# Order of the exponentials, evacuations and combinations in the attention stage of a hybrid decoder layer

### What does this kernel compute?

```python
# A: differential attention, 4 heads, two softmaxes a head, causal
sc = einsum("bqhcd,bkhcd->bhcqk", qblk, k) * scale     # c = 0, 1
p  = softmax(where(causal, sc, -inf), axis=-1)
pd = p[:, :, 0] - lam * p[:, :, 1]
a  = rms_norm(einsum("bhqk,bkhd->bqhd", pd, v), subln_g) * silu(ga)
# B: causal conv and gated linear recurrence (RG-LRU)
# C: dilated sliding-window attention, 4 heads; three (window, dilation) branches,
#    merged by their denominators, which is one softmax with a count per key
y  = concat([a, b, c], axis=-1) @ w_out
out = x + rms_norm(y, ln_post)
```

### What was edited?

ScalarE: in each slot both exponentials of unit u stand one behind the other; then come the evacuation of a projection half (if there is one) and all evacuations of the transposes of unit u-1. Before, the first part's evacuation (and the projection half) stood between the two exponentials. VectorE: `combine(u)` stands right behind `max_scores(u)`; norm, gating, the output's norm and the sample group's operations come after it. Before, they stood between the two. TensorE: a branch that was never taken (`PAIRED_FROM` is 0) is removed.

```diff
@@ scalar engine, slot loop
             for u in range(NSLOT):
                 if u < NU:
-                    exps(u, 0)
+                    for c in range(2):
+                        exps(u, c)
                 if u - 1 in Y_HALF_AT:
                     y_take(*Y_HALF_AT[u - 1])
                 if 1 <= u <= NU:
-                    pt_evac(u - 1, 0)
-                if u < NU:
-                    exps(u, 1)
-                if 1 <= u <= NU and len(parts_of(u - 1)) == 2:
-                    pt_evac(u - 1, 1)
+                    for c in parts_of(u - 1):
+                        pt_evac(u - 1, c)
                 if 2 <= u < NU + 2:
                     core_evac(u - 2)
@@ vector engine, slot loop
                 if u < NU:
                     max_scores(u)
+                    combine(u)
                 r = round_at(u, 7)
                 if r is not None:
                     root_squares(r)
...
                 sample_last(u - SAMPLE_AT)
-                if u < NU:
-                    combine(u)
@@ tensor engine, scores
-                if u < PAIRED_FROM:
-                    for c in range(2):
-                        score_free(pe, u, c)
-                        for k0 in range(0, w, 512):
-                            chunk(c, k0)
-                else:
-                    for c in range(2):
-                        score_free(pe, u, c)
-                    for k0 in range(0, w, 512):
-                        for c in range(2):
-                            chunk(c, k0)
+                for c in range(2):
+                    score_free(pe, u, c)
+                for k0 in range(0, w, 512):
+                    for c in range(2):
+                        chunk(c, k0)
```

More of the change, by code:

```diff
@@ L130 @@
 PER_SLOT = 4
-PAIRED_FROM = 0
 SAMPLE_AT = 9
```

### What does the profiler show before the change?

How to read it: one execution, slowest core, us unless ns; L and a number is a source line. 1 busy time by engine, 2 the same in 40 slices (tenths; PEclk the granted TensorE clock), 3 DMA queues, 4 the chain that set the end, 5 groups by cost and what they waited for, 6 DMA issues and landing times.

```text
span 844.4 us, 11681 instructions
## 1 busy us (share of the span) xinstructions
PE 718.7 (85%) x4312; PEld 569.0 (67%) x4312; DVE 457.1 (54%) x836; ACT 372.6 (44%) x801; POOL 304.4 (36%) x223
## 2 busy tenths in 40 slices
PE   4699989979999898996996688778888799899584
PEld 4599978858887676775773366557666677467463
DVE  5646674445676858788464443353355444543510
ACT  6513321303256263452531545643556565665631
POOL 4132456536444456375374233021002021312321
PEclk9699999979999999898997678778889999899787
DMA  8644667678868677776357612000000101261202
GB/s 234 218 116 126 188 222 236 202 280 262 257 220 283 204 235 220 258 245 224 100 175 278 122 50 69 32 14 1 1 0 19 46 1 63 87 4 40 87 26 75
DMA packets 80657, 116.48 MB, mean 138 GB/s; under 512 B 13655, under 2 KB 59143, under 8 KB 80602
## 3 DMA queue, kind: packets, MB, share of 16 engines
q0 software_dynamic: 18432, 67.12, 24.6%
q1 hardware_dynamic: 62170, 48.63, 20.5%
HBM read 105.10 MB, written 10.66 MB: 137 GB/s over the span
## 4 chain that ended last, share of the span: by engine, by line
PE 56%; DVE 13%; issue 9%; ACT 9%; DMA 7%; POOL 5%; POOLq 0%; SPq 0%; ACTq 0%; DVEq 0%
PE ps L1861 7%; PE ps L1821 7%; PE ps L1799 6%; PE ps L1801 5%; PE ps L1800 5%; DMA kbuf<-in_cache_a_k,index 5%; PE ps L1893 4%; PE ps L1894 3%; PE ps L1895 3%; PE ps L1849 3%; ACT E L1050 3%; PE ps L1774 3%; DVE kbuf L1261 3%; DVE sc L1262 2%; ACT PT L1061 1%
## 5 line engine op out<-in xcount | busy, mean ns | idle before, releaser
L1799 PE MATMUL ps<-xh,wh 128*128 128x344 f32 x576 | 204.9, 356 | 18.2 <-DVE passing L1240 15.3
L1800 PE MATMUL ps<-xl,wh 128*128 128x344 f32 x576 | 187.4, 325 | 0.0
L1801 PE MATMUL ps<-xh,wl 128*128 128x344 f32 x576 | 187.3, 325 | 0.0
L1799 PEld LDWEIGHTS ps<-xh,wh 128*128 128x128 f32 x576 | 111.5, 194 | 46.2 <-issue 25.9
L739 POOL DMA_INDIRECT kbuf<-in_cache_a_k,index x64 | 73.2, 1143 | 124.8 <-DVE sc L1262 119.1
L1800 PEld LDWEIGHTS ps<-xl,wh 128*128 128x128 f32 x576 | 112.1, 195 | 3.8 <-issue 3.8
L1801 PEld LDWEIGHTS ps<-xh,wl 128*128 128x128 f32 x576 | 111.4, 193 | 0.0
L1261 DVE TENSOR_TENSOR kbuf<-kbuf,qrep 128x1024 f32<-128x1024 f32 x64 | 81.4, 1273 | 52.4 <-DMA kbuf<-in_cache_a_k,index 52.3
L1050 ACT ACTIVATE E<-ps,negmax 128x1024 f32<-128x1024 f32 (+7 forms) x96 | 71.2, 742 | 78.0 <-DVE negmax L1448 77.9
L747 POOL DMA_INDIRECT vbuf<-in_cache_a_v,index x64 | 68.4, 1069 | 74.1 <-PE ps L1774 62.0
L732 POOL TENSOR_TENSOR wl<-wraw,wh 128x1024 fp32r<-128x1024 f32 x24 | 61.2, 2548 | 68.2 <-ACT wh L855 68.1
(11 more groups left out here) (259 smaller groups left out, 1174.9 us busy)
## 6 DMA issues: line engine op xcount, KB each, us to landing
wraw<-in_w_in SPq DMA_DIRECT2D x24, 512.0 KB, 6.1
xraw<-in_x_prompt SPq DMA_DIRECT2D x8, 512.0 KB, 5.8
wo_raw<-in_w_out SPq DMA_DIRECT2D x8, 512.0 KB, 7.8
x_res<-in_x_prompt SPq DMA_DIRECT2D x8, 512.0 KB
out<-y_sb SPq DMA_DIRECT2D x8, 512.0 KB, 3.1
kc<-in_cache_c_k SPq DMA_DIRECT2D x24, 128.0 KB, 5.2
vc<-in_cache_c_v SPq DMA_DIRECT2D x24, 128.0 KB, 4.8
gate_d<-passing SPq DMA_DIRECT2D x4, 516.0 KB, 5.2
```

Source lines behind the costliest of these rows:

```text
L1799: pe.matmul(pr, wh[t % 2][:, kt, :], xh[:, kt, cols], start=(kt == 0), stop=False)
L1800: pe.matmul(pr, wh[t % 2][:, kt, :], xl[:, kt, cols], start=False, stop=False)
L1801: ins = pe.matmul(pr, wl[t % 3][:, kt, :], xh[:, kt, cols], start=False, stop=(kt == KT - 1))
```

### How fast was the old version?

| | |
|---|---|
| Runs | 845.66, 853.26, 852.83 us; median 852.83 |
| Profiled execution | 846.2 us; its span, first to last instruction, 844.4 us |
| Mean granted TensorE clock | 0.899 of full speed |
| TensorE busy with matmuls | 718.7 us, 85% |
| VectorE, ScalarE, GpSimd busy | 457.1, 372.6, 304.4 us |

### Faster or slower?

New time over old: 0.944, so faster.

The changed kernel takes 806.25 us (median; 795.02 to 810.39, four runs), the kernel before in the same comparison 849.25 us (842.88 to 853.26, four runs). The ratio is 0.944, with an interval of 0.937 to 0.951: 5.6% faster. The forecast was 813 us.

A forecast was written before the change was run, and what follows sets the result against it. The attention stage was taken as bound by TensorE's work plus its holes. About 30 us of holes and 9 us of clock took the profiled 846.2 us to 807; scaled by 0.8% to the median, 813 us, range 793 to 842.

The forecast's parts named there:

- the forecast case: Attention stage: holes close and some clock comes back; 813 us, own range 803 to 822, chance 0.60.
- Holes: TensorE's waits in the attention stage: 29.8 us net would go, all terms summed without the clock.
- The table load: ScalarE, slot 8: the exponential's table load after a square root, 1.28 us, would leave 0.9 us of the score wait.
- Late evacuations: ScalarE, last four rounds: evacuations behind the second exponential make L1871 and L1091 later; 3.5 us lost.
- the early rounds: TensorE's L1871 and L1849 would no longer wait for part evacuations behind the second exponential: 1.5 us won.
- The combination: VectorE: combining right behind the minima would end three waits before the transposes, 7.5 us.
- Norm, gating and output norm at nothing: VectorE: this work between combination and next minima was costed at nothing, as 1 to 3 us are free there.
- Rival 3: VectorE's combination, norm and gating in series with the minima become the bound: 833 us, as a median 840; chance 0.15.
- The clock: TensorE, 480 to 680 us: 27 us lost to low clock; 9 us taken back from 560 on, nothing before.
- Rival 5: ScalarE's late evacuations hold up full transpose banks: 61 us cost against 30 won, 884 us; chance 0.05.

The follow-up runs named there:

- the second profile: A second profiled execution of the changed kernel, nothing altered, from its repeat in a later comparison: 812.9 us; that repeat's median 808.33 us, ratio 0.9464 to the kernel before.
- The kernel without roots: The changed kernel with all square roots of the attention stage turned into copies, so no table load is left (outputs not the layer's): 785.36 us, ratio 0.9295.
- the early roots: The changed kernel with norm squares ahead of the combination and square roots right behind the second exponential: 792.84 us, ratio 0.9303; second run 788.79 us, 0.9328.
- The filled kernel: The kernel before with three matmuls on zeros ahead of the scores in eleven slots from 8 to 23, nothing moved: 838.15 us, ratio 0.9876.
- the block moved: The changed kernel with the split of one output weight block (GpSimd's share included) in slot 8 instead of 9: 796.94 us, ratio 0.9415.

### Why was the prediction right?

813 us were forecast, with a range of 793 to 842, and 806.25 came, in the forecast case's own range of 803 to 822. The mechanism was the one stated: the second exponential had stood behind an evacuation of transposes that TensorE had not made yet, and taking it out closes the waits of the score matmuls, with the clock as a second gain. The size came out near partly by luck: 7.1 us less of holes than forecast and 4.5 us more from the clock went against each other (2.4 less and 2.7 more in the second profile, so part of either is scatter). The profiled executions compare closely too, 810.4 us for the 807 forecast, though that one was the longest of its four.

- **Holes: 29.8 us forecast, 22.7 measured.** The score waits were to fall to "some 10" (the terms of the sum leave 36.2 − 24.3 = 11.9) and stand at 16.4, or 13.4 in the second profile. The first 5.33 us stayed, as stated; 3.11 at the second place against 2.5; 0.93 in slot 8 against 0.9; 0.25 in slot 23 against 1.5. The rest behind slot 10 is 2.96 and not 1.7. From the first minimum to the scores it took 3.48 us (539.58 to 543.06), as counted (553.6 to 557.0). But TensorE's transposes were done 0.5 us after that minimum began (540.10), where by the old rows without their wait they would have been 1.7 us after it (553.57 + 1.75 = 555.3): they took 0.94 us at the high clock and not 1.75, and the clock had been 0.60 there before (553 to 560 us). In the second profile, with the low clock in this place, the wait isn't there.
- **The table load: the step that failed.** I costed it in slot 8 alone, "where TensorE has no projection work", and took the projection work as cover everywhere else. That cover isn't enough in slots 14, 17 and 20, where a root's load and the exponential's load stand next to each other with the root between them: 0.75 + 1.81 + 1.27 = 3.8 us. The kernel without roots shows that the loads cost more than these: 10 to 15 us of idle time in all, through late evacuations as well. In the kernel before they lay partly inside waits that the change took away. Part of this was there before, so it isn't all missing from the sum; but a stage that has lost its larger wait should be read again for what stood under it.
- **Late evacuations: −3.5 forecast, and +1.5 for the early rounds.** The waits for evacuations went from 13.8 to 18.0 us, 4.2 more in place of 2.0 more (2.6 more in the second profile). The size is of the right order and the cause was not the one I gave: with the old order in the late slots they are 18.7 us. TensorE arrives earlier at the same evacuations. The cause that I gave for the 3.5 us falls; that the faster TensorE is what makes them longer is argued and was not isolated.
- **The combination: 7.5 us forecast as waits that go.** They went. But "can go" as a term of its own is wrong: moved alone, it brings nothing (1.0034), since the time comes back before the scores. What it adds beside the other half isn't settled: 5.2 or 9.9 us of idle time in single profiles, and no time clear of the scatter.
- **Norm, gating and output norm at nothing.** They cost nothing that shows: no wait on them has a row. Rival 3, VectorE's chain as the bound, falls: behind the first slots, the score waits of slots without table load and without sample work are all gone.
- **The clock: 9 us forecast, 13.5 measured.** By the same working as there, the loss between 480 and 680 is now 0.14 x 72.8 + 0.07 x 73.4 + 0 = 15.3 us and was 27, so 12 came back. I gave nothing to 480 to 560, and 15.0 − 10.2 = 4.8 us came back there; I took 9 of the 12.3 behind it, and 7.2 came. The statement that this stretch would be bound by the minima and exponentials at full clock was not borne out: with the early roots it ran at 0.96 (second run) and was busy for 73.6 us of 80. The filled kernel shows the direction of cause. The Trainium skill's rule that activity lifts the clock ("TensorE: Matmul & The Clock Gate", Part 1) agrees with the direction in both.
- **Scatter.** The clock differs from one execution to the next: the changed kernel run again had 812.9 us at a mean of 0.925 and 795.93 us at 0.951. The time follows it only in part, since executions at 0.914 and 0.916 took 808.17 and 807.48 us, less than the one at 0.925. In the profile of the 812.9 us the second stage began at 457.3 us and not 451.8, so 5.5 us of it are of the first stage, which the change doesn't touch. A forecast from one profile can't be nearer than this 2%.
- **Rival 5, late evacuations by "Evacuate promptly"** (the Trainium skill, "PSUM — Partial Sum Buffer", Summary), did not come: read as a rule for each slot it would have made the kernel slower, and the rows with ScalarE waiting for the transposes decided rightly. Its price was too high by the rows named: the mean of the earlier trace rows is 0.742 us, which for 47 slots is 35 us and not 45, and rival 5 counts with 0.94 us as well.

### What carries over to other kernels?

On an engine that works in order, look for an instruction that stands behind one whose input another engine makes late; if it is ready earlier, move it ahead, and count the gain by the waits of the engine that needs it, not by either engine's busy time. When two reorderings release the same engine one after the other, they are not two gains: test or count them together. After the large wait is gone, read the stage again for table loads and operations that stand under it, and put the loads where the engine waits anyway.

### What did the runs show of the hardware?

- **A small VectorE operation can last as long as GpSimd's.** The m_c operation (two inputs in SBUF, 32 elements wide) took 2.37 us when it started 0.03 us behind GpSimd's, 2.06 us when 0.33 us behind (527.93 against 527.60, the second run of the early roots), 2.00 us when 0.39 us behind (the changed kernel's second profile), and ends within 0.06 us of it each time; alone, with the block moved, it took 0.18 us. GpSimd's operation took its usual 2.34 us. The Trainium skill ("SBUF — State Buffer", Who interferes with whom) says that a VectorE instruction with two SBUF inputs and a GpSimd instruction that reads SBUF contend, as the second input comes through a read interface that the two engines share, and that what they share is an exclusive lock; the rows agree with it.
- **A table load takes 1.28 us of ScalarE, with no gap around it.** In the rows above the load at 573.01 ends at 574.29 and the root starts at 574.31; the exponential starts 0.02 us behind its load. The drain of about 1380 ns that the Trainium skill gives on top ("ScalarE: Activation LUTs", What ACT_TABLE_LOAD costs) doesn't show in this stage's timeline.
- **Work on zeros can pay for itself.** 31.4 us of added matmuls made the kernel before 1.2% faster: 17.4 us of them went into holes, and against the other 14.0 the clock gave back 20.8.
